# Down projections of a two-layer streaming-encoder trunk: seven block products in place of eight for part of the weight chunks

## The chip, the cores and the metric

The kernel runs on one core of one Trainium2 chip. The metric is the device time of one execution in microseconds (us), the median of several runs. The engines are TensorE (PE in the rows, PEld its weight loads), VectorE (DVE), ScalarE (ACT), GpSimd (POOL) and the DMA queue of SyncE (SPq).

## What is computed

Two post-norm layers over 256 tokens with a model width of 2048: attention or a convolution module, then a gated ConvFFN of width 5632. The change lies in the last product of the ConvFFN, the down projection, once in each layer (`down0`, `down1`):

```python
def conv_ffn(h, w_up, dw, w_down):
    u = causal_depthwise_conv(h @ w_up, dw)
    gate, val = jnp.split(u, 2, axis=-1)
    return (jax.nn.silu(gate) * val) @ w_down      # (256 x 5632) @ (5632 x 2048)
...
        x = layer_norm(ALPHA * x + y, norm_g[i, 0], norm_b[i, 0])
        y = conv_ffn(x, ffn_w_up[i], ffn_dw[i], ffn_w_down[i])
        x = layer_norm(ALPHA * x + y, norm_g[i, 1], norm_b[i, 1])
```

## The kernel before, in words

**Products in three parts.** Every fp32 operand is kept as a rounded high part and the low rest, and each block product is three matmuls: high by high, high by low, low by high (`product`, `rows_chunk`). Weights come from memory in chunks of 128 x 1024 fp32 into a ring of four slots, `raw`. ScalarE rounds a chunk into `w_hi` (`round_hi`), VectorE subtracts and writes `w_lo` (`take_lo`), and TensorE uses the two. Four chunks, one for each slot, are a turn.

**Down projection.** The 2048 output columns are done in two halves of 1024. A half is 44 chunks of 128 rows of `w_down`, so eleven turns, 0 to 10. Per chunk TensorE makes four block products: two token blocks of 128 by two column blocks of 512, into PSUM banks 0 to 3, twelve matmuls of 512 columns. The last turn goes by bank (`half_end`): banks 0 and 1 are finished first, then 2 and 3, so that VectorE can add them to `x` while TensorE goes on.

**What waits for what.** The load of a slot's next chunk waits for `lo_ready` (VectorE has taken the low part). `round_hi` waits until the load has landed and until TensorE is done with the slot's last chunk (`chunks_done`). `take_lo` waits for `round_hi`, TensorE for `take_lo`. Each engine goes through its instructions in the order written.

**Around it.** In turn 3 of the first half VectorE also brings the gain and bias of the last norm into `x` (`residual_piece`, sixteen operations of 512 columns). At each half's end `norm_dve` adds the banks to `x` (`add_bank`) and takes statistics (`stat`); after the second half the mean and deviation of token block 0 and then of token block 1 follow (`deviation`), ScalarE centres block 0, and TensorE transposes the result for the next layer. After `down1` the two token blocks are finished on ScalarE and GpSimd (block 0) and on VectorE (block 1), and stored.

**Up projection.** Its loop has 22 groups of 256 hidden columns; VectorE makes the gated value (`up`) and ScalarE and VectorE split it into `hT`, the left operand of the down projection.

Of the kernel before, what the change touches and what calls it, by code (L numbers as in the profile page):

```python
# [26 lines left out]
ACT = mybir.ActivationFunctionType  # L27
# [36 lines left out]
BEHIND_GLU = 6  # L64
HALF_UNITS = NKV * TT // 2


# [15 lines left out]
def trunk(nc, x_in, wq, wk, wv, wo, sinks, w_in, conv_dw, conv_g, conv_b, w_out, w_up, ffn_dw, w_down,  # L83
          norm_g, norm_b, rope, out):
    with ExitStack() as ctx:
        def sem(name):
            return ctx.enter_context(nc.semaphore(name))
# [39 lines left out]
        newton = put("newton", [P, 3, TT], F32)  # L127
        shift = put("shift", [P, TT], F32)
        turned = put("turned", [P, 2, 2, T], F32)
        CROSS_AT = place[0]  # L130
# [32 lines left out]
        products = at("products", [P, max(ACT_TAPS), T], F32, HT_AT + 16384)  # L163
        added = at("added", [P, T], F32, HT_AT + 24576)

        norm_rows = at("norm_rows", [P, P], F32, HT_AT)
# [131 lines left out]

        def halves(pe, name, src, kt, free, done, src_ready=None):

            with pe.Fori(0, 2) as h:
                one_half(pe, name, src, kt, h, free, done, src_ready)

# [126 lines left out]
        ffn = [Group("_up0"), Group("_up1")]  # L430
        in_free = sem("in_free")
        gate_products = sem("gate_products")
        sigmoids, glu_done, pads_made = sem("sigmoids"), sem("glu_done"), sem("pads_made")
# [10 lines left out]

        def ffn_act(a, l, g, b, t0):
# [12 lines left out]
            splits(a, turn + 3, [1])  # L458
            a.wait_ge(s.gated, g + 2)
            nc.scalar.activation(hT[:, bass.ds(g * 2, 2), 0:T], up[:, 0], ACT.Copy).then_inc(s.hi, 1)  # L460
            splits(a, turn + 3, [2, 3])
            splits(a, turn + 4, [0, 1, 2])
# [7 lines left out]

        def ffn_dve(v, l, g, b, t0):

# [8 lines left out]
            for j in range(FW):  # L481
                for n, (side, m) in enumerate(tiles):
# [8 lines left out]
                    else:  # L491
# [6 lines left out]
            v.wait_ge(s.taps, (g + 1) * NT + 1)  # L498
            nc.vector.tensor_tensor(up[:, 0], act[:], conv[:, 1], ALU.mult).then_inc(s.gated, 1)
            splits(v, turn + 3, [1])  # L500
            v.wait_ge(s.gated, g + 2)
            v.wait_ge(s.hi, g + 2)
            h = hT[:, bass.ds(g * 2, 2), :]
            nc.vector.tensor_tensor(h[:, :, T:2 * T], up[:, 0], h[:, :, 0:T].bitcast(F32), ALU.subtract
                                    ).then_inc(s.lo, 1)
            splits(v, turn + 3, [2, 3])
            splits(v, turn + 4, [0, 1, 2])


# [78 lines left out]
        def add_bank(v, n, name, kt, h, b):  # L588

            s = norms[n]  # L590
            tok, c = b // 2, h * 2 + b % 2
            cols = x[:, tok, c * BANK:(c + 1) * BANK]
            bank_complete(v, s, name, kt, h, b)
            nc.vector.scalar_tensor_tensor(out=cols, in0=cols, scalar=ALPHA, in1=ps[:, b, :],
                                           op0=ALU.mult, op1=ALU.add).then_inc(s.summed, 1)
# [156 lines left out]

        def half_phase(eng, name, kt, after_half, update=None, done=RING):


            n = kt // RING
            for h in range(2):
                first = TURN[name] + h * n
                at = done if h == 0 else RING
                turn = first + at // RING  # L760
                if at % RING:
                    splits(eng, turn, range(at % RING, RING))
                    turn += 1
                if update is not None and h == 1 and done == kt:
                    for c in range(2, 4):
                        splits(eng, turn, [c - 2])
                        update(c)
                    splits(eng, turn, range(2, RING))
                    eng.wait_ge(res, 2 * 16)
                    turn += 1  # L770
                if update is not None and h == 0 and done < kt:
                    if done == RING:
                        splits(eng, turn)
                        turn += 1

                    for c in range(RING):
                        update(c)
                        splits(eng, turn, [c])
                    turn += 1
                split_turns(eng, turn, first + n - turn)  # L780
                after_half(h, first + n)
# [198 lines left out]
        def _(a):  # L980
# [115 lines left out]
            def norm_act(n):  # L1096

                def after(h, turn):
                    s = norms[n]
                    if h == 0:  # L1100
                        splits(a, turn)
                        nc.scalar.preload_act_table(ACT.Sqrt)
                        if n == 3:
                            a.wait_ge(ffn[1].free, 4 + KF - 2)
                            a.wait_ge(rows_landed[3], 32)
                            for c in range(4):
                                nc.scalar.activation(ps[:, 4 + c, :], rows[:, 0, c * BANK:(c + 1) * BANK], ACT.Copy,
                                                     scale=-0.5).then_inc(gain_kept, 1)
                        return
                    if n < 3:  # L1110
                        splits(a, turn, [0])
# [30 lines left out]
            def ffn_phase(l):  # L1142
                t0 = TURN[f"up{l}"]
                splits(a, t0 + 1, [RING - 1])
                splits(a, t0 + 2, range(RING - 1))
                with a.Fori(0, KF // 4) as pair:
                    for b in range(2):
                        ffn_act(a, l, pair * 2 + b, b, t0)

            ffn_phase(0)  # L1150
            half_phase(a, "down0", KF, norm_act(1), done=11)
            a.wait_ge(chunks_done, TURN["w_in"] * RING)
# [16 lines left out]
            for i, ks in enumerate(S_STEPS):  # L1169
# [18 lines left out]
            half_phase(a, "w_out", KD, norm_act(2), done=KD)  # L1188
            ffn_phase(1)

            half_phase(a, "down1", KF, norm_act(3), done=11)


        @block.vector
        def _(v):
            for s in (ffn[0].taps, ffn[0].gated, ffn[0].lo, ffn[1].taps, ffn[1].gated, ffn[1].lo,
                      norms[0].summed, norms[1].summed, norms[2].summed, norms[3].summed):
                v.sem_inc(s, 1)
# [214 lines left out]
            def ffn_phase(l):  # L1413
                t0 = TURN[f"up{l}"]
                splits(v, t0 + 1, [RING - 1])
                splits(v, t0 + 2, range(RING - 1))
                with v.Fori(0, KF // 4) as pair:
                    for b in range(2):
                        ffn_dve(v, l, pair * 2 + b, b, t0)

            ffn_phase(0)
            half_phase(v, "down0", KF, norm_dve(1, "down0", KF, in_free),
                       update=lambda c: residual_piece(v, 0, c), done=11)
            nc.vector.memset(glu[:, :, 0:CW - 1], 0.0).then_inc(pads_made, 1)
# [65 lines left out]
            for c in range(2):  # L1490
                residual_piece(v, 1, c)
            v.wait_ge(res, 16 + 8)
            half_phase(v, "w_out", KD, norm_dve(2, "w_out", KD, ffn[1].free),
                       update=lambda c: residual_piece(v, 1, c), done=KD)
            ffn_phase(1)
            def finish(c):
# [4 lines left out]
                                               ).then_inc(second_out, 1)  # L1501
            half_phase(v, "down1", KF, norm_dve(3, "down1", KF), update=lambda c: residual_piece(v, 2, c),
                       done=11)

# [19 lines left out]
        def _(pe):  # L1524
# [169 lines left out]
            pe.wait_ge(ffn[0].free, 4 + KF - 2)  # L1694
            halves(pe, "down0", hT, KF, norms[1].summed, norms[1].bank_done, (ffn[0].lo, FFN_STEP))

# [125 lines left out]
            pe.wait_ge(ffn[1].free, 4 + KF - 2)  # L1822
            halves(pe, "down1", hT, KF, norms[3].summed, norms[3].bank_done, (ffn[1].lo, FFN_STEP))

# [34 lines left out]
```

## Time and profile before

| | us |
|---|---|
| median of 3 runs (2048.3 to 2049.04) | 2048.43 |
| span of the profiled execution | 2046.5 |
| TensorE busy in the span | 2025.9 |
| VectorE busy | 1430.0 |
| ScalarE busy | 997.8 |
| `down0`: first to last matmul's end | 761.3 to 1000.8 |
| `down1`: first to last matmul's end | 1795.1 to 2034.6 |

The span runs from the first to the last instruction of one profiled execution; that execution has no other time of its own, and the median of the runs lies 1.9 us above the span. Busy times overlap between engines. The matmul rows have modelled ends, longer than the distance to the next one, so what a matmul takes is read from the distance of starts.

### The profile page before, as it was taken

The numbers are of one execution on the slowest core, as the hardware profiler recorded it, in microseconds if no ns is written. First come the engines' busy times: TensorE is split into PE (matmuls) and PEld (weight loads), VectorE is DVE, ScalarE is ACT, GpSimd is POOL, SyncE is SP. The second block draws the span as 40 slices with busy tenths as digits, with TensorE's granted clock in tenths as the row PEclk, the third lists the DMA queues.
The fourth block names the chain that finished last, engine by engine and source line by source line (L and its number), as shares of the span: only waits on it lengthen the run. The fifth ranks groups of instructions, "written<-read, shape, count | busy, mean of one in ns | idle before, by whom it ended". The sixth has DMA issues, their size and how long they took to land.

```text
span 2046.5 us, 35947 instructions
## 1 busy us (share of the span) xinstructions
PE 2025.9 (99%) x11440; PEld 1747.8 (85%) x11440; DVE 1430.0 (70%) x2231; ACT 997.8 (49%) x1327; POOL 215.9 (11%) x134
## 2 busy tenths in 40 slices
PE   9999999999999999999999999999999999999997
PEld 8877888888888888888899988888888888888886
DVE  5477687777677777454699998777777677774545
ACT  4455464444445444343566665645444444434432
POOL 1000000000000000000199940000000000000001
PEclk9999999999999999999999999999999999999999
DMA  7533556656656666555466655555665655676553
GB/s 265 190 128 130 196 155 198 192 174 197 193 184 187 198 200 224 194 192 192 134 188 183 184 178 196 167 182 187 199 186 180 201 185 178 194 258 221 190 193 131
DMA packets 346328, 383.79 MB, mean 188 GB/s; under 512 B 23151, under 2 KB 269471, under 8 KB 345201
## 3 DMA queue, kind: packets, MB, share of 16 engines
q1 hardware_dynamic: 344320, 373.12, 56.8%
q0 software_dynamic: 1360, 7.34, 0.9%
q10 hardware_dynamic: 576, 2.36, 0.3%
q8 instruction: 46, 0.75, 0.1%
q14 instruction: 26, 0.21, 0.0%
HBM read 380.24 MB, written 2.10 MB: 187 GB/s over the span
## 4 chain that ended last, share of the span: by engine, by line
PE 96%; DVE 2%; ACT 1%; issue 0%; DMA 0%; POOL 0%; ACTq 0%; POOLq 0%; DVEq 0%
PE ps L350 32%; PE ps L346 16%; PE ps L248 11%; PE ps L249 11%; PE ps L250 11%; PE ps L1719 8%; PE ps L263 1%; PE ps L265 1%; PE ps L264 1%; PE ps L686 0%; PE ps L1620 0%; PE ps L1631 0%; PE ps L1647 0%; PE ps L321 0%; DVE w_lo L216 0%
## 5 line engine op out<-in xcount | busy, mean ns | idle before, releaser
L216 DVE TENSOR_TENSOR w_lo<-raw,w_hi 128x1024 fp32r<-128x1024 f32 x636 | 775.5, 1223 | 488.5 <-ACT w_hi L211 483.6
L211 ACT ACTIVATE w_hi<-raw 128x1024 fp32r<-128x1024 f32 x704 | 744.0, 1059 | 685.3 <-PE ps L250 320.4
L350 PE MATMUL ps<-xT,w_hi 128*128 128x512 f32 x2800 | 960.7, 394 | 0.0
L346 PE MATMUL ps<-xT,w_lo 128*128 128x256 f32 x2800 | 749.7, 277 | 0.0
L350 PEld LDWEIGHTS ps<-xT,w_hi 128*128 128x128 f32 x2800 | 513.2, 188 | 107.2
L346 PEld LDWEIGHTS ps<-xT,w_lo 128*128 128x128 f32 x2800 | 525.9, 188 | 14.9
L248 PE MATMUL ps<-w_hi,hT 128*128 128x512 f32 x828 | 324.1, 391 | 0.0
L250 PE MATMUL ps<-w_hi,hT 128*128 128x512 f32 x828 | 322.4, 389 | 0.0
L249 PE MATMUL ps<-w_lo,hT 128*128 128x512 f32 x828 | 322.3, 389 | 0.0
L1719 PE MATMUL ps<-xT,w_hi 128*128 128x256 f32 x1024 | 186.7, 284 | 1.6 <-DVE xT L716 1.4
L248 PEld LDWEIGHTS ps<-w_hi,hT 128*128 128x128 f32 x828 | 155.4, 188 | 34.6 <-issue 1.4
L250 PEld LDWEIGHTS ps<-w_hi,hT 128*128 128x128 f32 x828 | 155.4, 188 | 32.6
L249 PEld LDWEIGHTS ps<-w_lo,hT 128*128 128x128 f32 x828 | 155.5, 188 | 31.4
L1719 PEld LDWEIGHTS ps<-xT,w_hi 128*128 128x128 f32 x1024 | 160.3, 192 | 2.6 <-DVE xT L716 2.1
L938 POOL TENSOR_TENSOR w_lo<-raw,w_hi 128x1024 fp32r<-128x1024 f32 x62 | 147.5, 2413 | 16.0 <-DVE xT L716 16.0
L568 DVE SCALAR_TENSOR_TENSOR ps<-glu,conv_taps,ps 128x256 f32<-128x256 f32 x363 | 144.9, 482 | 1.3 <-ACT ps L531 1.3
L1719 PE MATMUL ps<-xT,w_lo 128*128 128x256 f32 x512 | 144.4, 283 | 0.0
L493 DVE SCALAR_TENSOR_TENSOR conv<-up,ffn_taps,conv 128x254 f32<-128x254 f32 (+1 forms) x352 | 142.5, 476 | 0.0
L457 ACT ACTIVATE act<-conv 128x512 f32<-128x512 f32 x44 | 27.9, 634 | 165.6 <-DVE conv L493 165.6
L396 POOL DMA_DIRECT2D rows<-in_norm_g_dram x2 | 1.1, 568 | 987.1 <-PE ps L350 987.1
L1719 PEld LDWEIGHTS ps<-xT,w_lo 128*128 128x128 f32 x512 | 98.0, 192 | 0.0
L467 DVE TENSOR_TENSOR up<-cross,ps 128x512 f32<-128x512 f32 x88 | 56.6, 685 | 51.1 <-ACT cross L451 51.1
(194 smaller groups left out, 1414.6 us busy)
## 6 DMA issues: line engine op xcount, KB each, us to landing
raw<-in_ffn_w_up_dram SPq DMA_DIRECT2D x704, 256.0 KB, 3.1
raw<-in_ffn_w_down_dram SPq DMA_DIRECT2D x352, 256.0 KB, 3.3
raw<-in_conv_w_in_dram SPq DMA_DIRECT2D x128, 256.0 KB, 3.1
raw<-in_attn_wq_dram SPq DMA_DIRECT2D x64, 256.0 KB, 3.3
raw<-in_attn_wo_dram SPq DMA_DIRECT2D x64, 256.0 KB, 3.3
raw<-in_conv_w_out_dram SPq DMA_DIRECT2D x64, 256.0 KB, 3.4
raw<-in_attn_wk_dram SPq DMA_DIRECT2D x16, 256.0 KB, 5.3
raw<-in_attn_wv_dram SPq DMA_DIRECT2D x16, 256.0 KB, 3.5
```

The lines of the kernel that those rows point to most:

```text
L211: nc.scalar.activation(w_hi[:, slot, :], raw[:, slot, :], ACT.Copy).then_inc(hi_ready, 1)
L216: v.tensor_tensor(w_lo[:, slot, :], raw[:, slot, :], w_hi[:, slot, :].bitcast(F32), ALU.subtract).then_inc(lo_ready, 1)
L248: nc.tensor.matmul(ps[:, bank, :], hi, wh, start=(first and j == 0), stop=False)
L249: nc.tensor.matmul(ps[:, bank, :], hi, wl, start=False, stop=False)
L250: mm = nc.tensor.matmul(ps[:, bank, :], lo, wh, start=False, stop=(last and j == len(products) - 1))
L346: nc.tensor.matmul(ps[:, bank, 0:T], wl, xT[:, k, 0:T], start=False, stop=False, skip_group_check=True)
L350: mm = nc.tensor.matmul(ps[:, bank, :], wh, xT[:, k, :], start=(k == 0), stop=(k == KD - 1), skip_group_check=True)
L467: nc.vector.tensor_tensor(up[:, side], cross[:, side], ps[:, 4 * b + 2 * side:4 * b + 2 * side + 2, 0:T], ALU.add).then_inc(s.free, 1)
L493: nc.vector.scalar_tensor_tensor(out=conv[:, side, m, j:T], in0=up[:, side, m, 0:T - j], scalar=tap, in1=conv[:, side, m, j:T], op0=ALU.mu ...
L568: nc.vector.scalar_tensor_tensor(out=o if j == n - 1 else halves[i], in0=glu[:, u % 2, j:j + T], scalar=conv_taps[:, u, j:j + 1], in1=halv ...
L938: nc.gpsimd.tensor_tensor(w_lo[:, slot, :], raw[:, slot, :], w_hi[:, slot, :].bitcast(F32), ALU.subtract).then_inc(lo_ready, 1)
L1719: mm = nc.tensor.matmul(ps[:, 2 * (u % 2) + side, 0:T], w[:, q, col:col + P], xT[:, k, columns], start=(k == 0 and of_w == of_x), stop=(k ...
```

## The change

In turns 4 to 9 of each half (`FORMS_FROM`, `FORMS_TO`), the chunks in slots 2 and 3 are multiplied together. The left side is a 2 x 2 matrix of blocks (two token blocks by two row chunks), the right side one too (two row chunks by two column blocks). In place of eight block products there are seven, of sums of blocks. In the up projection, in the groups that feed these chunks, VectorE writes the left sums (`forms`, `make_forms`) in place of the gated value and its split. In the form turns ScalarE and VectorE split seven left forms and three right sums, and VectorE makes the right sums from `raw` and overwrites one block of `raw` with the fourth. Seven accumulators are used: banks 0 and 1 and 2 take three of the products directly, banks 4 to 7 take the others, and `correct` adds these to `x` with their signs at each half's end. `add_bank` then adds banks 0 to 3 plainly, since `correct` has scaled `x`. ScalarE's last-norm copy of the gain to banks 4 to 7 moves from the end of `down1`'s first half to the end of its second.

```diff
+        def form_pair(pe, l, h, r):
...
+            pe.wait_ge(forms_split, h * N_FORMS + (n + 1))
...
+            pe.wait_ge(lo_ready, chunks + 3)
+            form_product(0, buffer, w_hi[:, 2, 0:BANK], w_lo[:, 2, 0:BANK], 0, False, False)
+            form_product(5, buffer, w_hi[:, 2, BANK:CE], w_lo[:, 2, BANK:CE], 1, False, False
+                         ).then_inc(chunks_done, 1)
+            pe.wait_ge(lo_ready, chunks + 4)
+            form_product(1, buffer, w_hi[:, 3, 0:BANK], w_lo[:, 3, 0:BANK], 4, first, last)
+            form_product(3, buffer, w_hi[:, 3, BANK:CE], w_lo[:, 3, BANK:CE], 6, first, last
+                         ).then_inc(chunks_done, 1)
+            pe.wait_ge(sums_split, h * N_FORMS + (n + 1))
+            form_product(2, buffer, sums_hi[:, 0], sums_lo[:, 0], 7, first, last)
+            form_product(4, buffer, sums_hi[:, 1], sums_lo[:, 1], 5, first, last)
+            form_product(6, buffer, sums_hi[:, 2], sums_lo[:, 2], 2, False, False).then_inc(pair_done, 1)
...
+        def make_forms(v, l, g, turn):
...
+            nc.vector.tensor_tensor(form(0, 2), act[:, :, 0:P], conv[:, 1, :, 0:P], ALU.mult).then_inc(s.hi, 1)
+            nc.vector.tensor_tensor(form(6, 2), act[:, :, P:T], conv[:, 1, :, P:T], ALU.mult).then_inc(s.gated, 1)
...
+            nc.vector.tensor_tensor(form(2), form(7), form(6), ALU.subtract).then_inc(formed[l], 1)
+            nc.vector.tensor_tensor(form(3), form(1), form(7), ALU.subtract)
...
+            nc.vector.tensor_tensor(form(4), form(1), form(2), ALU.subtract).then_inc(formed[l], 1)
...
+            nc.vector.tensor_tensor(form(5), form(0), form(4), ALU.subtract).then_inc(s.lo, 1)
...
+        def forms_act(a, l, turn, r, i):
...
+            splits(a, turn, [0, 1])
+            if i >= 2:
+                a.wait_ge(pair_done, i - 1)
...
+            nc.scalar.activation(forms_hi[:, i % 2], forms[:, 8 * g:8 * g + 7, :], ACT.Copy).then_inc(forms_rounded, 1)
+            splits(a, turn, [2])
+            a.wait_ge(column_sum, i + 1)
+            splits(a, turn, [3])
+            if i >= 1:
+                a.wait_ge(pair_done, i)
+            a.wait_ge(sums_made, 3 * (i + 1))
+            nc.scalar.activation(sums_hi[:], sums[:], ACT.Copy).then_inc(sums_rounded, 1)
...
+        def forms_dve(v, l, turn, r, i):
...
+            splits(v, turn, [0, 1])
+            v.wait_ge(raw_landed[2], turn * 32 + 32)
+            v.wait_ge(raw_landed[3], turn * 32 + 32)
...
+        def correct(v, h, i):
...
+            v.wait_ge(pair_done, (i + 1) * N_FORMS)
+            at_ = i * CORRECTIONS + 1
+            for to, bank in ((x11, p1), (x12, r6), (x21, p1), (x22, r6)):
+                nc.vector.scalar_tensor_tensor(out=to, in0=to, scalar=ALPHA, in1=bank, op0=ALU.mult, op1=ALU.add
+                                               ).then_inc(corrected, 1)
+            for n, (to, bank, op, after) in enumerate((
+                    (x12, p1, ALU.subtract, 2), (x21, r6, ALU.subtract, 3), (x22, p1, ALU.subtract, 4),
+                    (x12, r5, ALU.add, 5), (x21, p7, ALU.add, 6), (x22, r5, ALU.add, 7), (x22, p7, ALU.subtract, 10))):
+                v.wait_ge(corrected, at_ + after)
+                nc.vector.tensor_tensor(to, to, bank, op).then_inc(corrected, 1)
```

VectorE's instructions after the change at turn 4 of the first half of `down0`. Lines are those of the changed kernel: L228 is `take_lo`, L879 to L884 make the right sums, L887 and L891 take the low parts of forms and sums. The first row is the end of turn 3 and the two chunks in slots 0 and 1 of turn 4.

```order
L228 TENSOR_TENSOR w_lo<-raw,w_hi 128x1024 [waits hi_ready] x3
L879 TENSOR_TENSOR sums<-raw 128x512 [waits raw_landed3,raw_landed2]
L880 TENSOR_TENSOR raw<-raw 128x512
L882 TENSOR_TENSOR sums<-sums,raw 128x512 [waits sums_made]
L884 TENSOR_TENSOR sums<-sums,raw 128x512 [waits sums_made]
L887 TENSOR_TENSOR forms_lo<-forms,forms_hi 128x896 [waits forms_rounded]
L228 TENSOR_TENSOR w_lo<-raw,w_hi 128x1024 [waits hi_ready] x2
L891 TENSOR_TENSOR sums_lo<-sums,sums_hi 128x1536 [waits sums_rounded]
```

Before, a turn there is four `take_lo` and nothing else; now six more operations stand among them, four of them ahead of the `take_lo` of slot 2.

VectorE's instructions before the change at the end of the first half of `down0` (L594 is `add_bank`, L600 `stat`; a half's loop over turns ends just ahead of it):

```order
L594 SCALAR_TENSOR_TENSOR x<-x,ps 128x512 [waits bank_done1] x2
L600 BN_STATS stats<-x 128x6 [waits summed1] x2
L216 TENSOR_TENSOR w_lo<-raw,w_hi 128x1024 [waits hi_ready]
L594 SCALAR_TENSOR_TENSOR x<-x,ps 128x512 [waits bank_done1]
L216 TENSOR_TENSOR w_lo<-raw,w_hi 128x1024 [waits hi_ready]
L594 SCALAR_TENSOR_TENSOR x<-x,ps 128x512 [waits chunks_done]
```

and after it (L903 and L909 are `correct`, L677 is `add_bank`, L685 `stat`; the first row is turn 10's four `take_lo`):

```order
L228 TENSOR_TENSOR w_lo<-raw,w_hi 128x1024 [waits hi_ready] x4
L903 SCALAR_TENSOR_TENSOR x<-x,ps 128x512 [waits pair_done]
L903 SCALAR_TENSOR_TENSOR x<-x,ps 128x512 x3
L909 TENSOR_TENSOR x<-x,ps 128x512 [waits corrected] x7
L677 TENSOR_TENSOR x<-x,ps 128x512 [waits corrected,bank_done1] x2
L685 BN_STATS stats<-x 128x6 [waits summed1] x2
L228 TENSOR_TENSOR w_lo<-raw,w_hi 128x1024 [waits hi_ready]
L677 TENSOR_TENSOR x<-x,ps 128x512 [waits corrected,bank_done1]
L228 TENSOR_TENSOR w_lo<-raw,w_hi 128x1024 [waits hi_ready]
L677 TENSOR_TENSOR x<-x,ps 128x512 [waits corrected,chunks_done]
```

Eleven operations of 512 columns have come in ahead of the first `add_bank`. The same eleven stand ahead of the second half's adds.

## Rows read from the trace of the kernel before

**Rows 1.** The page: busy time (share) x instructions; share of the chain that ended last.

```profile
PE 2025.9 (99%) x11440; PEld 1747.8 (85%) x11440; DVE 1430.0 (70%) x2231; ACT 997.8 (49%) x1327; POOL 215.9 (11%) x134
PE 96%; DVE 2%; ACT 1%; issue 0%; DMA 0%; POOL 0%; ACTq 0%; POOLq 0%; DVEq 0%
```

**Rows 2.** Waits within 760 to 1000 us: total us, times, longest us.

```profile
ACT w_hi L211 <- PE ps L250: 123.0, 75, 1.7
DVE w_lo L216 <- ACT w_hi L211: 104.7, 72, 1.6
```

**Rows 3.** Stretches, `down0` and `down1`: length, then busy (instructions) per engine, granted clock, DMA.

```profile
761.30:1000.80 239.50, 239.50 (x1057) 197.99 (x1055) 129.57 (x136) 96.26 (x96) 3.60 (x4) 1.00 0.58 198
1795.10:2034.60 239.50, 239.50 (x1057) 197.97 (x1055) 129.71 (x138) 97.11 (x98) 2.77 (x5) 1.00 0.57 198
```

**Rows 4.** Timeline of TensorE (start, us, engine, line): first and last of `down0`'s 1056 matmuls.

```profile
761.28 0.39 PE L248 MATMUL ps<-w_hi,hT 128*128 128x512 f32 x1
...
1000.43 0.39 PE L265 MATMUL ps<-w_hi,hT 128*128 128x512 f32 x1
```

**Rows 5.** Groups by line and shape: busy us, mean ns of one, idle before.

```profile
L216 DVE TENSOR_TENSOR w_lo<-raw,w_hi 128x1024 fp32r<-128x1024 f32 x636 | 775.5, 1223 | 488.5 <-ACT w_hi L211 483.6
L211 ACT ACTIVATE w_hi<-raw 128x1024 fp32r<-128x1024 f32 x704 | 744.0, 1059 | 685.3 <-PE ps L250 320.4 <-PE ps L350 250.4 <-PE ps L265 46.8
L460 ACT ACTIVATE hT<-up 128x512 f32 x44 | 27.9, 634 | 11.0 <-DVE up L499 11.0
```

**Rows 6.** Timeline of VectorE in turns 2 to 4 of `down0`'s first half.

```profile
784.40 1.23 DVE L216 TENSOR_TENSOR w_lo<-raw,w_hi 128x1024 fp32r<-128x1024 f32 x1 [1.55 <-ACT w_hi L211]
785.54 1.28 DVE L744 SCALAR_TENSOR_TENSOR x<-x,rows 128x512 f32<-128x512 f32 x2
...
787.95 1.22 DVE L216 TENSOR_TENSOR w_lo<-raw,w_hi 128x1024 fp32r<-128x1024 f32 x1
...
798.59 3.49 DVE L216 TENSOR_TENSOR w_lo<-raw,w_hi 128x1024 fp32r<-128x1024 f32 x3
```

**Rows 7.** Tile `raw`, 780 to 810 us: its DMAs from issue to landing.

```profile
DMA to landing us min/median/max: 2.7/3.3/5.2
```

**Rows 8.** Timeline of a steady stretch of `down0`: a chunk's end, its slot's next split.

```profile
861.70 0.39 PE L250 MATMUL ps<-w_hi,hT 128*128 128x512 f32 x1
862.13 1.06 ACT L211 ACTIVATE w_hi<-raw 128x1024 fp32r<-128x1024 f32 x1 [1.60 <-PE ps L250]
863.22 1.23 DVE L216 TENSOR_TENSOR w_lo<-raw,w_hi 128x1024 fp32r<-128x1024 f32 x1 [1.44 <-ACT w_hi L211]
```

**Rows 9.** Timelines of VectorE, ScalarE, TensorE at the end of `down0`.

```profile
994.74 0.69 DVE L594 SCALAR_TENSOR_TENSOR x<-x,ps 128x512 f32<-128x512 f32 x1 [2.38 <-PE ps L265]
995.46 0.69 DVE L600 BATCH_NORM_STATS2 stats<-x 128x6 f32<-128x512 f32 x1
...
999.21 0.69 DVE L594 SCALAR_TENSOR_TENSOR x<-x,ps 128x512 f32<-128x512 f32 x1 [0.35 <-DVE rstd L622]
999.93 0.69 DVE L600 BATCH_NORM_STATS2 stats<-x 128x6 f32<-128x512 f32 x1
1000.86 0.69 DVE L594 SCALAR_TENSOR_TENSOR x<-x,ps 128x512 f32<-128x512 f32 x1 [0.23 <-PE ps L265]
...
1000.53 1.51 ACT L650 ACTIVATE x<-x,shift,rstd 128x512 f32<-128x512 f32 x2
...
1001.38 1.36 PE L686 MATMUL ps<-ident,x 128*128 128x128 f32 x8 [0.56 <-ACT x L650]
```

**Rows 10.** Timelines of VectorE and GpSimd at the end of `down1`.

```profile
2028.54 0.69 DVE L594 SCALAR_TENSOR_TENSOR x<-x,ps 128x512 f32<-128x512 f32 x1 [2.38 <-PE ps L265]
...
2032.90 0.68 DVE L594 SCALAR_TENSOR_TENSOR x<-x,ps 128x512 f32<-128x512 f32 x1
...
2034.66 0.69 DVE L594 SCALAR_TENSOR_TENSOR x<-x,ps 128x512 f32<-128x512 f32 x1 [0.35 <-PE ps L265]
...
2043.22 0.42 DVE L1520 TENSOR_TENSOR x<-ps,rows 128x256 f32<-128x256 f32 x1
...
2042.49 0.72 POOL L975 TENSOR_TENSOR x<-x,rows 128x256 f32<-128x256 f32 x1
```

**Rows 11.** Timeline of VectorE in one group of the up projection.

```profile
503.71 0.68 DVE L499 TENSOR_TENSOR up<-act,conv 128x512 f32<-128x512 f32 x1
...
510.06 1.22 DVE L216 TENSOR_TENSOR w_lo<-raw,w_hi 128x1024 fp32r<-128x1024 f32 x1 [1.49 <-ACT w_hi L211]
```

More of the change, by code:

```diff
@@ L297, in one_half, with form_product @@
             half_end(pe, name, src, kt, h, done, src_ready, order)
-        def halves(pe, name, src, kt, free, done, src_ready=None):
-            with pe.Fori(0, 2) as h:
-                one_half(pe, name, src, kt, h, free, done, src_ready)
+        def form_product(form, buffer, wh, wl, bank, first, last):
+            hi, lo = forms_hi[:, buffer, form], forms_lo[:, buffer, form]
+            nc.tensor.matmul(ps[:, bank, :], hi, wh, start=first, stop=False)
+            nc.tensor.matmul(ps[:, bank, :], hi, wl, start=False, stop=False)
+            return nc.tensor.matmul(ps[:, bank, :], lo, wh, start=False, stop=last)
@@ new lines, in down @@
+        def down(pe, l, free, done):
+            name, src_ready = f"down{l}", (ffn[l].lo, FFN_STEP)
+            with pe.Fori(0, 2) as h:
+                for k in range(KF - RING):
+                    r, slot = k // RING, k % RING
+                    if FORMS_FROM <= r < FORMS_TO and slot >= 2:
+                        if slot == 2:
+                            form_pair(pe, l, h, r)
+                        continue
+                    source_wait(pe, src_ready, k)
+                    rows_chunk(pe, h * (KF // RING) + (TURN[name] + r), slot, hT, four_parts(k), k == 0,
+                               False, lambda b: pe.wait_ge(free, h * (b + 1) + 1))
+                end = range(KF - RING, KF)
+                order = [(bank, k) for bank in (0, 1) for k in end[:-1]] + [(bank, end[-1]) for bank in (0, 1)]
+                order += [(bank, end[0]) for bank in (2, 3)] + [(bank, k) for bank in (2, 3) for k in end[1:]]
+                half_end(pe, name, hT, KF, h, done, src_ready, order)
@@ L751, in residual_piece, with out_phase @@
                                         ).then_inc(res, 1)
-        def half_phase(eng, name, kt, after_half, update=None, done=RING):
-            n = kt // RING
+        def out_phase(eng, after_half, update=None):
+            n = KD // RING
             for h in range(2):
[L758 to L773, printed above, removed]
-                        turn += 1
-                    for c in range(RING):
[L777 to L780, printed above, removed]
@@ new lines, in out_phase @@
+                first = TURN["w_out"] + h * n
+                if h == 1:
+                    turn = first + 1
+                    if update is not None:
+                        for c in range(2, 4):
+                            splits(eng, turn, [c - 2])
+                            update(c)
+                        splits(eng, turn, range(2, RING))
+                        eng.wait_ge(res, 2 * 16)
+                        turn += 1
+                    split_turns(eng, turn, first + n - turn)
@@ L1145, in ffn_phase @@
                 splits(a, t0 + 2, range(RING - 1))
-                with a.Fori(0, KF // 4) as pair:
-                    for b in range(2):
-                        ffn_act(a, l, pair * 2 + b, b, t0)
+                for of, to in FORM_RANGES:
+                    with a.Fori(of, to) as pair:
+                        for b in range(2):
+                            ffn_act(a, l, pair * 2 + b, b, t0, of == FORMS_FROM and b == 1)
             ffn_phase(0)
-            half_phase(a, "down0", KF, norm_act(1), done=11)
+            down_phase(a, 0, norm_act(1))
             a.wait_ge(chunks_done, TURN["w_in"] * RING)
@@ L1416, in ffn_phase @@
                 splits(v, t0 + 2, range(RING - 1))
-                with v.Fori(0, KF // 4) as pair:
-                    for b in range(2):
-                        ffn_dve(v, l, pair * 2 + b, b, t0)
+                for of, to in FORM_RANGES:
+                    with v.Fori(of, to) as pair:
+                        for b in range(2):
+                            ffn_dve(v, l, pair * 2 + b, b, t0, of == FORMS_FROM and b == 1)
             ffn_phase(0)
-            half_phase(v, "down0", KF, norm_dve(1, "down0", KF, in_free),
-                       update=lambda c: residual_piece(v, 0, c), done=11)
+            down_phase(v, 0, norm_dve(1, "down0", KF, in_free), lambda c: residual_piece(v, 0, c))
             nc.vector.memset(glu[:, :, 0:CW - 1], 0.0).then_inc(pads_made, 1)
@@ L1694, in _ @@
             pe.wait_ge(ffn[0].free, 4 + KF - 2)
-            halves(pe, "down0", hT, KF, norms[1].summed, norms[1].bank_done, (ffn[0].lo, FFN_STEP))
+            down(pe, 0, norms[1].summed, norms[1].bank_done)
             def c_turn(i):
```

126 lines of the change are left out of this document (102 added, 24 removed).

## The prediction

> **What bounds the kernel now.** I read the page first: TensorE is busy 99% of the span and is 96% of the chain that ended last [rows 1]. So only two things count: how many matmuls there are, and whether TensorE is ever made to wait. The stretches of the two down projections say the same more closely: TensorE is busy for all of 239.5 us, at a granted clock of 1.00, while VectorE has 129.6 us of work and ScalarE 96.3 [rows 3]. From the first start to the last start of `down0` there are 1055 steps in 239.15 us [rows 4], so a matmul of 512 columns costs 226.7 ns. A block product is three (0.68 us), a chunk twelve (2.72 us), a turn 48 (10.88 us). The waits show who follows whom: ScalarE waits for TensorE before nearly every chunk, VectorE for ScalarE [rows 2]. TensorE waits for neither. Their lead comes from the timeline: a chunk's last matmul ends at 861.70 + 0.39, ScalarE starts at 862.13 (0.04 later), VectorE at 863.22 (0.03 after ScalarE's end) [rows 8]. So `w_lo` of a slot is ready 0.04 + 1.06 + 0.03 + 1.23 = 2.36 us after the slot came free, and is used 3 x 2.72 = 8.16 us after that: a cushion of about 5.7 us.
>
> **What is removed.** One block product in each form turn: 3 matmuls x 6 turns x 2 halves x 2 layers = 72, at 226.7 ns each: 16.3 us. A form turn is then 45 matmuls or 10.20 us. It has about as many waits on TensorE as a turn had, all for things ready in time (below), so I add nothing for them. The new matmuls have the old shape, 512 columns against 128 x 128.
>
> The row gives 226.7 ns a matmul [rows 4]. The Trainium skill, TensorE: Matmul & The Clock Gate, "Back-to-back issue gap", has two figures for this width: N/2.4 + 2.5 ns, about 216, for a single matmul, and some 131 ns sustained. By the first the 72 would be worth 15.5 us, by the second 9.4. The trace agrees with neither; the nearer one changes the sum by 0.8 us.
>
> **What is added on VectorE and ScalarE in a form turn.** Durations overlap, so occupancy is the distance of starts: 1.14 us for 1024 columns (784.40 to 785.54), 0.60 for 512 (four operations from 785.54 to 787.95) [rows 6]. The slope between them is 1.055 ns a column. So 896 columns take 1.00 and 1536 take 1.68 us. A dependent pair of 512-column operations starts 0.72 apart (994.74, 995.46) [rows 9]. A form turn on VectorE is four `take_lo` 4.56, four sums 3 x 0.60 + 0.72 = 2.52, low part of forms 1.00, low part of sums 1.68: together 9.76 us against TensorE's 10.20. It is 96% full but not the bound. ScalarE, by its rows of 1.06 and 0.63 us for 1024 and 512 columns [rows 5], has 4 x 1.06 + 0.95 + 1.49 = 6.7 us.
>
> Does it come in time? Let S be the end of the matmuls of the turn before. ScalarE and VectorE reach the next turn's slot 0 at S + 2.72 + 0.04 + 1.06 + 0.03 = S + 3.85 and slot 1 at S + 6.57, so VectorE, which waits there for TensorE, goes on: `take_lo` of slot 1 at 6.57, sums at 7.71, 8.31, 8.91, 9.63, low forms 10.23, slot 2 at 11.23, slot 3 at 12.37, low sums 13.51, free at 15.2. The next turn starts at S + 10.20. Its slot 2 is wanted 5.3 us after that and ready at 2.3, slot 3 wanted at 6.6 and ready at 3.4, the sums wanted at 8.0 and ready at 13.51 + 1.76 - 10.20 = 5.1. The cushion is 2.9 us, and the order repeats itself each turn. In the first half it begins late: `residual_piece` in turn 3 leaves VectorE behind, its three `take_lo` from 798.59 end at 802.08 [rows 6]. Slot 3 of turn 4 can only be loaded after the first of these (799.8), lands at 799.8 + 3.3 [rows 7] = 803.1, and the low sums are ready about 810.9. TensorE starts turn 4 at 761.28 + 64 x 3 x 0.2267 = 804.8 and wants them at 812.8: a cushion of 1.9, which grows by 0.4 a turn. So the form turns hide all of it.
>
> The loads have a loop of their own: from slot 3's landing VectorE needs 0.60 + 0.60 + 0.72 + 0.60 + 1.00 + 1.14 + 1.23 = 5.9 us to free slot 3 again, and the next landing comes 3.3 us later [rows 7]: 9.2 us, under 10.20.
>
> **In the up projection** the forms replace two operations of 512 columns (1.20 us) by two of 256 and four of 128, by the slope 0.66 + 4 x 0.20 and some dependent waits, about 2 us. It is in 12 of 44 groups, and VectorE has 1.5 us idle before each later `take_lo` of a group [rows 11]. I cost it at nothing. If that idle time were gone, it would be 12 x 0.8 = 10 us.
>
> **What is added at each half's end.** Let T be the end of turn 9. Before, T = 1000.82 - 10.88 = 989.94, and the first `add_bank` stands at T + 4.80, right after bank 0 is complete [rows 9]. After, slot 3 of turn 10 is free at T - 10.20 + 8.16 = T - 2.04 (three products of sums still follow), so its `take_lo` starts at T - 0.91 and `correct` at T + 0.23. Eleven operations of 0.60, the last but the first of its dependents 0.72 behind, as is the first add: 0.23 + 9 x 0.60 + 0.72 + 0.72 = T + 7.07 for the first `add_bank`. It is 2.27 us later than before. PSUM as a source costs nothing more (0.69 like the others [rows 9]).
>
> First halves (two): adds at 7.07 and 7.67, statistics at 8.27 and 8.87, `take_lo` of slot 0 at 9.47, ready at 10.70; the next half wants it at 10.72. The add of bank 3 is done at 13.03 and wanted at 12.76. I take 0.35 us each, 0.7 in all.
>
> End of `down0`: the row chain from first add to third add is 999.21 - 994.74 = 4.47 [rows 9], so the third stands at T + 11.54, the fourth 1.34 behind at 12.88, where it stood at 10.92: 1.96 later. The first token block's centring (1000.53) and the first transposes (1001.38) are 2.27 later. The layer restarts about 2.1 us late.
>
> End of `down1`: from first to third add 4.36 us [rows 10], so fourth add at T + 12.77 against 10.92: VectorE's last operation 1.85 later. GpSimd's last goes with token block 0, 2.27 later. Their old ends are 2043.64 and 2043.21 [rows 10], so the new ones agree at 2045.5: 1.9 us. The gain's copy on ScalarE, four of 0.6 us, falls into its idle time ahead of the first root.
>
> **Sum.** -16.3 + 0.7 + 2.1 + 1.9 = -11.6. The span goes from 2046.5 to 2034.9; with the same 1.9 us around it as now, the median is 2036.8.
>
> Bounds. The half ends hang on `correct`: it could start no earlier than T, so at best they cost 1 us less in all. If every operation took its whole duration (0.69) instead of 0.60, it is 1 us later at each of four ends, 4 us in all. Form turns: at best 226.7 ns as taken; at worst each of the three new waits of a turn (forms, slot 3's half-length step, sums) costs the 0.04 us seen from a semaphore to its follower [rows 8], 24 x 3 x 0.04 = 2.9 us.
>
> **The rivals.**
> 1. VectorE's whole durations count, not the distance of starts. Then a form turn is 4 x 1.23 + 4 x 0.69 + 1.09 + 1.76 + 0.1 = 10.6 us, 0.4 over TensorE's. Six turns eat 2.4 us of cushion, TensorE still doesn't stall there, but VectorE reaches `correct` about 1.6 us later and `correct` itself is 1 us longer: 4 x 2.6 = 10 us. The median would be near 2047. Against it: the five operations from 784.40 on keep the shorter distance [rows 6]. Chance 7%.
> 2. TensorE pays for the waits inside a form turn (the worst case above, and a little at the pair's start): 2.5 to 4 us, 2039.5 to 2041. For it: the waits are now half a chunk apart. Against: no wait of TensorE on ready data shows in the stretches. Chance 12%.
> 3. Slower: loads land late. VectorE now reads slots 2 and 3 of `raw` before it frees them, four sums ahead, so the loop of landings above is 5.9 + landing time. It passes 10.20 at a landing of 4.3 us. At 5.2, the longest in rows 7, it is 11.1: 0.9 a turn, 5.4 over a half, of which the cushion holds 2.9, and `correct` comes up to 3 us later: (2.5 + 3) x 4 = 22 us, the median 2059. It decides for slower from a landing of about 4.8 as the usual one. The two loads of slots 2 and 3 are now issued 1.14 us apart, which speaks for it; a DMA share of 0.58 and a median of 3.3 [rows 3, 7] against. Chance 5%.
> 4. The half ends are cheaper, or the first halves free: 2035 to 2036. It is inside the likeliest case's range.
>
> **How the numbers follow.** The likeliest case has 74%, its own range 2035.3 to 2038.5. With rival 2 the range reaches 2040.5, and holds 84%. 2% is left for what I don't see. A measurement here can tell 0.2%, 4.1 us. Faster by more (under 2044.3): the likeliest case, rival 2 and a part of rival 1: 0.89. Same: the most of rival 1: 0.05. Slower: rival 3 and a part of the rest: 0.06.
>
> **What the changed profile should show.** 11368 matmuls. Form turns of 10.2 us with TensorE never idle. VectorE nearly full in them, with a short wait ahead of `take_lo` of slot 1 alone. The low sums some 2.9 us ahead of their product. `correct` from T + 0.2, the first add at T + 7.1. The restart after `down0` 2 us later against T, and the last operations 1.9 later. If TensorE waits inside form turns, or the first add stands much behind T + 7.1, I am wrong in the way of a rival.

## The result: slower by a third of a per cent, against a forecast of 0.57% faster

The changed kernel takes 2055.89 us, median of 5 runs (2054.14 to 2057.6); before 2048.43. The ratio is 1.0035 with a 95% interval of 1.0023 to 1.0047. The forecast was 2036.8, range 2035.0 to 2040.5. The profiled execution has a span of 2054.6 us where I had worked out 2034.9: 19.7 us to explain.

The page of the kernel after, the lines that answer to [rows 1] (busy time and instructions; share by engine of the chain that ended last):

```profile
PE 2019.1 (98%) x11368; PEld 1736.1 (84%) x11368; DVE 1577.0 (77%) x2467; ACT 1043.2 (51%) x1363; POOL 215.7 (11%) x134
PE 80%; DVE 12%; DMA 4%; issue 2%; ACT 1%; SPq 1%; POOL 1%; POOLq 0%; ACTq 0%; DVEq 0%
```

The 72 matmuls are gone (11440 to 11368). But the chain, 96% TensorE before, now runs through VectorE, SyncE and the loads for a fifth of the span. The chain of waits of the kernel after, 819 to 836 us, in `down0`'s first half (start, us, what), shows how:

```profile
818.56 2.28 DVE w_lo L228 x2
...
820.86 0.10 SPq L216
...
821.05 0.33 SPq L216
...
821.58 3.19 DMA raw<-in_ffn_w_down_dram
824.77 0.77 issue
825.54 0.69 DVE sums L879
826.23 0.60 DVE raw L880
826.84 0.61 DVE sums L882
...
827.47 0.69 DVE sums L884
828.16 1.00 DVE forms_lo L887
829.17 2.28 DVE w_lo L228 x2
...
832.18 3.19 DMA raw<-in_ffn_w_down_dram
835.38 0.47 issue
835.85 0.69 DVE sums L879
```

It is a closed loop and TensorE is not in it: VectorE frees slot 3, SyncE issues its two DMAs, they land, VectorE makes the sums, takes the low parts, and frees slot 3 again. From the end of `take_lo` of slot 3 (820.84) to the next first sum (825.54) it takes 4.7 us. It is 0.7 us until the second DMA is issued (821.58). The chain gives only 3.19 us to that DMA and calls the next 0.77 "issue", but by the landing times of tile `raw` the two DMAs issued in 821 to 822 us, those of slot 3, took

```profile
DMA to landing us min/median/max: 3.6/3.7/3.9
```

The second is the one of 3.9: 821.58 + 3.9 is 825.5, right at the first sum. In the five turns it takes 4.0, 3.9, 3.6, 4.4 and 3.6 us, and each time the first sum starts about 0.1 us behind it. I had put 3.3 for all of it. The other turns of this half read the same off VectorE's timeline:

```profile
804.22 0.69 DVE L879 TENSOR_TENSOR sums<-raw 128x512 f32<-128x512 f32 x1 [1.81 <-DMA raw<-in_ffn_w_down_dram]
...
814.93 0.69 DVE L879 TENSOR_TENSOR sums<-raw 128x512 f32<-128x512 f32 x1 [0.88 <-issue]
...
846.93 0.69 DVE L879 TENSOR_TENSOR sums<-raw 128x512 f32<-128x512 f32 x1 [1.25 <-issue]
...
857.29 0.69 DVE L879 TENSOR_TENSOR sums<-raw 128x512 f32<-128x512 f32 x1 [0.52 <-issue]
...
870.27 2.48 DVE L903 SCALAR_TENSOR_TENSOR x<-x,ps 128x512 f32<-128x512 f32 x4
872.66 4.40 DVE L909 TENSOR_TENSOR x<-x,ps 128x512 f32<-128x512 f32 x7
877.16 1.29 DVE L677 TENSOR_TENSOR x<-x,ps 128x512 f32<-128x512 f32 x2
```

Five turns from 804.22 to 857.29, 10.6 us each, with VectorE idle ahead of the sums. TensorE needs 10.2. At the half's end the lateness comes due. TensorE's timeline there, and the stretches 879 to 885 us (length, busy of each engine, granted clock, DMA share and GB/s):

```profile
878.62 0.39 PE L277 MATMUL ps<-w_hi,hT 128*128 128x512 f32 x1
880.90 0.49 PE L260 MATMUL ps<-w_hi,hT 128*128 128x512 f32 x1 [1.90 <-DVE w_lo L228]
```

```profile
879.00:881.00 2.00, 0.10 (x2) 0.10 (x1) 2.00 (x4) 1.98 (x3) 0.00 (x0) 1.00 0.01 4
881.00:883.00 2.00, 2.00 (x6) 1.60 (x7) 2.00 (x3) 1.00 (x1) 0.00 (x0) 0.60 0.38 104
883.00:885.00 2.00, 2.00 (x6) 1.55 (x6) 2.00 (x4) 0.00 (x0) 0.00 (x0) 0.54 0.74 265
```

T, the end of turn 9, is 879.01 (the modelled end of the half's last matmul) less 10.88 of matmuls and 0.65 of waiting inside the last turn, 867.5. `correct` starts at T + 2.8 where I had 0.2, and the first add stands at T + 9.7 where I had 7.1. The next half starts after a step of 2.28 us instead of 0.23. And then the granted clock is down to 0.5 to 0.6, near the lower of its two levels (1.2 GHz in place of 2.4), for some 3.5 us: a matmul takes 0.43 in place of 0.23, about 1.6 us more. TensorE waits inside the form turns and the first add stands late, the two signs by which I had said I would know that I was wrong.

The first half of `down1` is the worst. Timelines of TensorE, VectorE and GpSimd there, and the landing of tile `raw` in 1836 to 1852 us:

```profile
1847.94 0.80 PE L314 MATMUL ps<-w_hi,forms_hi 128*128 128x512 f32 x1 [3.37 <-DVE w_lo L228]
...
1843.12 0.69 DVE L879 TENSOR_TENSOR sums<-raw 128x512 f32<-128x512 f32 x1 [6.89 <-issue]
...
1833.12 0.53 POOL L1116 DMA_DIRECT2D rows<-in_norm_g_dram x1 [35.86 <-DVE x L835]
```

```profile
DMA to landing us min/median/max: 3.2/6.1/9.2
```

GpSimd starts to load the last norm's rows, 2 MB, at 1833.12, right when `residual_piece` is done. The load of turn 4's slot 3 stands among them, VectorE is idle for 6.9 us, TensorE for 3.4. The kernel before had this too, in 1828 to 1850 us:

```profile
DMA to landing us min/median/max: 2.8/5.8/9.3
```

but there TensorE did not wait. A load was wanted only by ScalarE and VectorE for the split, and from freeing a slot to TensorE's next use of it there were 5.7 + 10.9 us, less 2.4 for the split: some 14 us, by my estimate, against 9.3.

By halves (start of one to start of the next, or to the last start): before 119.69, 119.46, 119.68, 119.48. After 119.58, 117.73, 125.85, 117.72, where my sum had 115.96, 115.38, 115.95, 115.40. So 3.6, 2.4, 9.9 and 2.3 us were lost, 18.2 in all, and 1.5 more outside the halves: 0.1 between `down0` and `down1`, 1.4 behind `down1`.

### The profile page after: what moved, and what is told of

Same layout as the page of the kernel before. It is cut to its first block, busy times and chain, and to the rows that moved or that the text cites. A ratio compares the mean times of both kernels' runs of the same rounds, so it can differ in the third digit from the quotient of the medians.

```text
span 2054.6 us, 35854 instructions
## 1 busy us (share of the span) xinstructions
PE 2019.1 (98%) x11368; PEld 1736.1 (84%) x11368; DVE 1577.0 (77%) x2467; ACT 1043.2 (51%) x1363; POOL 215.7 (11%) x134
## 4 chain that ended last, share of the span: by engine, by line
PE 80%; DVE 12%; DMA 4%; issue 2%; ACT 1%; SPq 1%; POOL 1%; POOLq 0%; ACTq 0%; DVEq 0%
PE ps L404 32%; PE ps L400 16%; PE ps L1868 8%; PE ps L260 7%; PE ps L262 6%; PE ps L261 6%; DMA raw<-in_ffn_w_down_dram 4%; DVE w_lo L228 4%; DVE forms_lo L887 1%; DVE x L909 1%; DVE sums L884 1%; DVE sums L879 1%; SPq L216 1%; DVE sums L882 1%; DVE raw L880 1%
## 5 line engine op out<-in xcount | busy, mean ns | idle before, releaser
L228 DVE TENSOR_TENSOR w_lo<-raw,w_hi 128x1024 fp32r<-128x1024 f32 x636 | 771.5, 1223 | 333.7 <-ACT w_hi L223 325.6
L260 PE MATMUL ps<-w_hi,hT 128*128 128x512 f32 x636 | 251.4, 395 | 4.0 <-DVE w_lo L228 4.0
L262 PE MATMUL ps<-w_hi,hT 128*128 128x512 f32 x636 | 249.3, 392 | 0.0
L261 PE MATMUL ps<-w_lo,hT 128*128 128x512 f32 x636 | 249.1, 392 | 0.0
L260 PEld LDWEIGHTS ps<-w_hi,hT 128*128 128x128 f32 x636 | 120.3, 189 | 32.2 <-issue 6.2
L262 PEld LDWEIGHTS ps<-w_hi,hT 128*128 128x128 f32 x636 | 120.0, 189 | 25.6
L261 PEld LDWEIGHTS ps<-w_lo,hT 128*128 128x128 f32 x636 | 120.3, 189 | 24.8
```

Source lines behind the costliest of these rows:

```text
L228: v.tensor_tensor(w_lo[:, slot, :], raw[:, slot, :], w_hi[:, slot, :].bitcast(F32), ALU.subtract).then_inc(lo_ready, 1)
L260: nc.tensor.matmul(ps[:, bank, :], hi, wh, start=(first and j == 0), stop=False)
L261: nc.tensor.matmul(ps[:, bank, :], hi, wl, start=False, stop=False)
L262: mm = nc.tensor.matmul(ps[:, bank, :], lo, wh, start=False, stop=(last and j == len(products) - 1))
```

## Experiments

Two theories of the form turns: the landing loop above, and my rival 1, VectorE's sheer work. Beside them the late rows, and the corrections at the half ends.

**Low parts first.** In `forms_dve` the slots are freed ahead of the low part of the forms.

```diff
+            splits(v, turn, [2, 3])
             v.wait_ge(forms_rounded, i + 1)
             g = 2 * r + 1
             nc.vector.tensor_tensor(forms_lo[:, i % 2], forms[:, 8 * g:8 * g + 7, :], forms_hi[:, i % 2].bitcast(F32),
                                     ALU.subtract).then_inc(forms_split, 1)
-            splits(v, turn, [2, 3])
             v.wait_ge(sums_rounded, i + 1)
```

> One edit to the changed kernel: in a form turn VectorE takes the low parts of slots 2 and 3 ahead of the low part of the forms, so the slots are freed 1.0 us earlier after their landing. Theory of the landing loop (landing of slot 3, four sums, low forms, two low parts, two DMA issues, landing again, 10.6 us a turn in the changed kernel's trace): the loop falls to 9.6 us, under TensorE's 10.20, the form turns of down0 no longer fall behind, the stall of 2 us at the first half's end goes and with it the stretch at half clock behind it; down1 keeps its stall at the first form turn, from the late rows. 2045 to 2049 us. Rival, VectorE's own occupancy is too long: its sum of work is unchanged, so the time stays at 2056.

2046.83 us, ratio to before 0.9993 (0.9984 to 1.0003). The time is inside the expectation, and the same operations in another order are worth 9 us against the changed kernel. Timeline of VectorE:

```profile
814.01 0.69 DVE L879 TENSOR_TENSOR sums<-raw 128x512 f32<-128x512 f32 x1
...
823.76 0.69 DVE L879 TENSOR_TENSOR sums<-raw 128x512 f32<-128x512 f32 x1
...
833.59 0.68 DVE L879 TENSOR_TENSOR sums<-raw 128x512 f32<-128x512 f32 x1
```

The first turns are now 9.8 us, and VectorE is not idle ahead of the sums: it is bound by its own work, which is the 9.76 that I had worked out. Later it has caught up and waits for ScalarE, which waits for TensorE. What is left is the rows, one wait of TensorE of 4.6 us in `down1`, and 2.6 us of idle time at the end of `down0`, where the corrections are.

**Rows late.**

```diff
             pool.wait_ge(res, 3 * 16)
+            pool.wait_ge(chunks_done, (TURN["down1"] + KF // RING + 1) * RING)
```

> One edit to the changed kernel: GpSimd loads the last norm's rows (2 MB) when down1's second half has begun, not in turn 4 of its first half. Theory: these 2 MB share the DMA engines with the load of the slots that the first form turn reads, 9 us from issue to landing, and TensorE's idle of 3.4 us and the half clock after it come from that. They go, about 5 us, and down1's first half looks like down0's, with its stall at the end: 2049 to 2052 us. Rival, the stall is the landing loop's own: no change, 2056.

2051.22 us, ratio 1.0013 (1.0004 to 1.0023): 4.7 us less than the changed kernel by the medians. The ten runs scatter, from 2047.82 to 2053.58, and the trace is of the fastest. In it the longest landing of `raw` in 1828 to 1845 us is 5.2 us in place of 9.2, and the first half of `down1` takes 120.3 us in place of 125.9. VectorE's wait ahead of the first sums in `down1` falls from 6.9 to 1.8 us:

```profile
1836.66 0.69 DVE L879 TENSOR_TENSOR sums<-raw 128x512 f32<-128x512 f32 x1 [1.84 <-issue]
```

**Both.**

> Both edits, the low parts first and the rows late. If the landing loop and the rows are the whole of what the prediction missed, its sum holds: 16.3 us fewer matmuls, 0.7 us at two half ends, 2.1 and 1.9 us at the ends of the layers: 2036.8 us, 2035.5 to 2038.5, with a granted clock of 1.00 through both down projections. If form turns or the corrections cost more than I worked out by themselves, it stays above 2040.

2041.07 us, ratio 0.9960 (0.9946 to 0.9975). It is 14.8 us under the changed kernel and 4.3 above my sum, outside the range of the expectation. On top of the low parts first the late rows are worth 5.8 us. TensorE no longer waits in the form turns, and the half ends are where I had put them. At the end of the first half of `down0` T is 867.52, and `correct` and the first add start at T + 0.2 and T + 7.1 (timeline of VectorE):

```profile
867.72 2.48 DVE L903 SCALAR_TENSOR_TENSOR x<-x,ps 128x512 f32<-128x512 f32 x4
...
874.61 1.28 DVE L677 TENSOR_TENSOR x<-x,ps 128x512 f32<-128x512 f32 x2
```

The granted clock is 1.00 through both down projections, as expected. But behind `down0` TensorE is idle for 2.6 us, as the corrections make it, and the clock falls after that (timeline of TensorE, then stretches 998 to 1002 us):

```profile
997.64 1.78 PE L771 MATMUL ps<-ident,x 128*128 128x128 f32 x8 [2.59 <-ACT x L735]
```

```profile
998.00:1000.00 2.00, 1.95 (x11) 1.71 (x10) 1.65 (x8) 1.83 (x4) 1.31 (x1) 0.61 0.00 1
1000.00:1002.00 2.00, 2.00 (x12) 2.00 (x11) 0.74 (x2) 0.16 (x1) 0.00 (x0) 0.54 0.66 193
```

With the low parts first alone TensorE was idle at the same place for as long, and the clock stayed:

```profile
997.13 1.36 PE L771 MATMUL ps<-ident,x 128*128 128x128 f32 x8 [2.58 <-ACT x L735]
```

```profile
998.00:1000.00 2.00, 2.00 (x20) 1.96 (x19) 1.72 (x7) 1.67 (x3) 0.81 (x1) 1.00 0.00 0
```

From `down0`'s last matmul to `down1`'s first it is 796.3 us there and 797.9 with both edits.

**One operation more inside the loop, and one outside.** Both on the changed kernel.

```diff
+            nc.vector.tensor_tensor(sums[:, 0], b11, b12, ALU.add).then_inc(extra, 1)
+            v.wait_ge(extra, i + 1)
             nc.vector.tensor_tensor(sums[:, 0], b11, b12, ALU.add).then_inc(sums_made, 1)
```

```diff
             v.wait_ge(sums_rounded, i + 1)
+            nc.vector.tensor_tensor(sums_lo[:, 0], sums[:, 0], sums_hi[:, 0].bitcast(F32), ALU.subtract
+                                    ).then_inc(extra, 1)
+            v.wait_ge(extra, i + 1)
             nc.vector.tensor_tensor(sums_lo[:], sums[:], sums_hi[:].bitcast(F32), ALU.subtract
```

> The changed kernel with one operation more in each form turn: the first right sum is made twice, the second after the first, so 0.72 us more of VectorE between the landing of slot 3 and the freeing of slots 2 and 3. Theory of the landing loop: a form turn goes from 10.6 to 11.3 us, 24 x 0.7 = 17 us less what cushion the second halves have (some 2 us each), so 13 to 17 us above the changed kernel: 2069 to 2073. Rival, VectorE's total work is the bound: 24 x 0.7 = 17 us too; the next run tells the two apart.

> The changed kernel with the same 0.7 us more of VectorE in each form turn, but behind the freeing of the slots: the low part of the first sum is taken once by itself ahead of the whole. Theory of the landing loop: VectorE is idle 0.5 to 1.3 us ahead of the sums of each turn but the first, waiting for the landing, and the extra work goes into that idle time: at most 2 us above the changed kernel, 2056 to 2058. Rival, VectorE's total work is the bound: as dear as in the loop, 13 to 17 us.

Inside the loop: 2073.13 us, ratio 1.0124 (1.0108 to 1.0139), 17.2 above the changed kernel, 24 times 0.72 (the expectation had 13 to 17). Outside: 2055.54 us, ratio 1.0034 (1.0021 to 1.0048), the changed kernel's time. The same 0.7 us of VectorE costs its full price in one place and nothing in the other. Timelines of VectorE, with the operation inside the loop:

```profile
828.56 0.69 DVE L880 TENSOR_TENSOR sums<-raw 128x512 f32<-128x512 f32 x1 [0.77 <-issue]
...
839.67 0.69 DVE L880 TENSOR_TENSOR sums<-raw 128x512 f32<-128x512 f32 x1 [0.54 <-issue]
```

and outside:

```profile
825.58 0.68 DVE L880 TENSOR_TENSOR sums<-raw 128x512 f32<-128x512 f32 x1
...
831.38 0.69 DVE L892 TENSOR_TENSOR sums_lo<-sums,sums_hi 128x512 fp32r<-128x512 f32 x1
...
836.04 0.69 DVE L880 TENSOR_TENSOR sums<-raw 128x512 f32<-128x512 f32 x1
```

The two pairs of rows are turns of 11.1 and 10.5 us. Over the form turns of this half the distances are 11.1 to 11.7 us inside the loop, after a first one of 13.1, and 10.5 to 11.0 outside, 10.6 on average, as in the changed kernel. Outside, nearly all idle time ahead of the sums has gone (0.41 us is left, in one turn). That settles the form turns: the loop, not VectorE's work. Had VectorE's work alone filled 10.6 us, as in rival 1, the second version would have had turns of 11.3.

**Corrections left out.** The version with both edits, without the seven later operations of `correct`, so those parts of the result are missing.

```diff
-            for n, (to, bank, op, after) in enumerate((
...
+            v.wait_ge(corrected, at_ + 4)
+            v.sem_inc(corrected, 7)
```

> The version with both edits and six form turns, with seven of the eleven correction operations left out at each half's end (their parts of the result are missing). My step at the half ends says the first add then stands where it stood before the change, bound by bank 0, so 0.7 + 2.1 + 1.9 = 4.7 us go, and with TensorE's shorter idle at the end of down0 the half clock there too (1.4 us in that version's profile): 2035 to 2036.5. If the corrections cost nothing at the ends, 2041 stays.

2034.83 us, ratio 0.9934 (0.9921 to 0.9948): 6.2 us less than with them. I had 4.7 for them and 1.4 for the clock; the time is 0.2 below the range. The restart after `down0` is at the distance of before, 0.94 us from the last matmul's start, and the clock stays:

```profile
994.10 0.39 PE L277 MATMUL ps<-w_hi,hT 128*128 128x512 f32 x1
995.04 1.36 PE L771 MATMUL ps<-ident,x 128*128 128x128 f32 x8 [0.56 <-ACT x L735]
```

**Five form turns, corrections ahead of the last turn, and behind it.** Turns 4 to 8, with both edits; `down_phase` of the first:

```diff
-FORMS_FROM, FORMS_TO = 4, 10
+FORMS_FROM, FORMS_TO = 4, 9
...
-                split_turns(eng, first + FORMS_TO, n - FORMS_TO)
+                split_turns(eng, first + FORMS_TO, 1)
                 if eng is not SPLIT["act"]:
                     correct(eng, h, i)
+                split_turns(eng, first + FORMS_TO + 1, n - FORMS_TO - 1)
```

The second keeps the change's order. In both, the double buffer of the forms goes by the turn's number.

> Both edits and five form turns (4 to 8) in place of six, with the corrections ahead of the splits of the last turn. 12 matmuls x 5... that is 60 fewer in all, 13.6 us, and the first add of each half's end stands where it stood before the change, so the ends cost nothing: 2048.4 - 13.6 = 2034.8 us, 2034 to 2036.5. If the corrections' place does not matter, it is slower than the version with six form turns, by the 12 matmuls or 2.7 us.

> Both edits and five form turns, but with the corrections where the change has them, behind the last turn's splits. Against the version with five form turns and the corrections ahead of the last turn it loses the 4.7 us of the half ends, if my step at the ends holds, but the pairs are now done a whole turn earlier and the corrections still start only after the last split, at T + 2 or so: 2040 to 2043. If their place does not matter, 2037.

Ahead: 2036.98 us, ratio 0.9943 (0.9929 to 0.9957), 2.2 us above the expectation, outside its range, and the best of all complete versions, 11.4 under the kernel before. Behind: 2053.09 us, ratio 1.0025 (1.0015 to 1.0035), far outside the expectation of 2040 to 2043. The place alone is worth 16 us. Timeline of VectorE with the corrections ahead:

```profile
863.36 3.68 DVE L228 TENSOR_TENSOR w_lo<-raw,w_hi 128x1024 fp32r<-128x1024 f32 x3
868.53 1.23 DVE L228 TENSOR_TENSOR w_lo<-raw,w_hi 128x1024 fp32r<-128x1024 f32 x1 [1.49 <-ACT w_hi L223]
872.14 1.37 DVE L677 TENSOR_TENSOR x<-x,ps 128x512 f32<-128x512 f32 x2 [2.38 <-PE ps L277]
```

VectorE waits 2.38 us for bank 0 again, as before the change. With them behind, VectorE and, at the end of `down0`, TensorE:

```profile
868.70 1.23 DVE L228 TENSOR_TENSOR w_lo<-raw,w_hi 128x1024 fp32r<-128x1024 f32 x1 [1.55 <-ACT w_hi L223]
869.84 2.47 DVE L903 SCALAR_TENSOR_TENSOR x<-x,ps 128x512 f32<-128x512 f32 x4
...
1002.51 1.75 PE L771 MATMUL ps<-ident,x 128*128 128x128 f32 x7 [4.72 <-ACT x L735]
```

My expectation had the start right and the price wrong. After a plain turn slot 3 comes free only at T, not at T - 2.04, and `correct` starts at T + 2.3 (T is 867.56, 0.04 ahead of ScalarE's last split). Those 2.05 us come on top of a margin that was already zero, at all four ends: 8.2 us beside the 4.7 of my sum. By the traces of the two versions the step to the next half is 2.2 us longer, twice, the stretch from `down0` to `down1` 4.9 us (with the clock's fall after the idle time of 4.72 us) and the one behind `down1` 4.4 us. The second halves take another 2 us, most of it in `down1`, where the clock fell after the longer step.

## Why the prediction was wrong

**The step that failed** is "The loads have a loop of their own", the sum 5.9 + 3.3 = 9.2 us. The 5.9 was right to a tenth. The 3.3 was the median time from a DMA's issue to its landing in a stretch of the kernel before; what the loop has is the time from freeing a slot to having all of it, 4.4 to 5.2 us here. It is 0.7 us until the second of the slot's two DMAs is issued, and then that DMA's own landing, 3.6 to 4.4 us in place of 3.3. So the loop was 10.6 us and not 9.2, over TensorE's 10.20. The four DMAs of slots 2 and 3, now issued within 1.7 us (819.92 to 821.58), took 3.2, 3.5, 3.6 and 3.9 us in this order; before, where each slot's two came about 2.7 us after the last slot's, the median in 810 to 870 us was 3.2 and the longest 4.2. That they hold each other up fits this, but no run moves them apart. I had written that the loop passes TensorE at a landing of 4.3 us and turns the kernel slower at about 4.8. It was rival 3, with a chance of 5%, and its price of 22 us is close to the 19.7 that came. That closeness is in part luck: the rival has the same loss at all four half ends, where 3.6, 2.4, 9.9 and 2.3 us were measured, and it has neither the rows nor the clock. The pair of experiments with one operation more shows it, and the reordering, 9.1 us by the medians, mends it.

**The window of the landings** failed with it. [rows 7] are from `down0`. In `down1` the same turn has the last norm's rows beside it, with landings up to 9.3 us in the trace of before, which I had not looked at since TensorE waited for none of them there. With the rows late, 4.7 us go, or 5.8 where the low parts come first, and the longest landing beside those turns is 5.2 us. The Trainium skill, DMA: Bandwidth & Descriptors, "Issuing engines are not separate DMA queues", says that DMAs of all issuing engines run on the same 16 engines and interleave; the landing of 9.2 us beside GpSimd's rows agrees.

**The clock** was in no term. In the changed kernel TensorE was idle for 1.9, 3.4 and 2.1 us (ahead of 880.90, 1847.94 and 1921.29), and each time its granted clock fell to 0.5 to 0.6 for the 2 to 4 us after: 1.4 to 1.6 us each. The price shows against the trace with the rows late. There TensorE was idle for 1.90 us at 880.85, the clock stayed at 1.00, and `down0`'s second half took 116.3 us in place of 117.7. So of the 2.4 and 2.3 us lost in the second halves 1.4 each are the clock's.

**What is removed** was right: 72 matmuls, but not all of the old price. Matmuls that read the right sums stand 233 ns apart in the version with five form turns, nine in 2.10 us, where the others keep 227. Over 24 pairs that is 1.4 us. It is in the direction of rival 2, but these matmuls are slow one after another and not only behind a wait; why, no run here tells.

**VectorE's work** was right: 9.76 us a turn by my sum, 9.75 and 9.83 where the loop no longer binds. Rival 1 is out. The forms in the up projection cost nothing that shows: `down0` starts at 761.32 in the changed kernel, at 761.28 before.

**The half ends** were right once the form turns are on time: `correct` at T + 0.2 and the first add at T + 7.1 as in my sum, 4.7 us expected, 6.2 measured with the clock's part. But the version with the corrections behind a plain turn shows how little margin my 0.35 us rested on.

**With both faults mended** the sum of the prediction is 4.3 us too good, and 4.8 against the span of the profiled execution. Of the 4.8, 1.4 are the matmuls of the sums, 1.2 lie between `down0` and `down1`, where the clock fell, and 0.7 ahead of `down0`, which the changed kernel with the same up projection does not show. The rest, 1.2 in the halves in small steps and 0.3 behind `down1`, stays open.

## What to carry to other kernels

When a ring slot gets a second reader ahead of the instruction that frees it, write down the loop from freeing to freeing with every issue in it, and take the landing as the time until all of the slot can be used: the issue of its last DMA and that DMA's own landing, not the median of all. Where the chain of a profile puts a wait down to "issue", compare it with the landing times of the tile. Look at the landing times in each place where the new reader stands, above all where the bounding engine waited for none before. Work at a stage's end can be cheaper one turn earlier, where the engine has idle time: here one form turn a half was given up for it, 2.7 us of matmuls, and the kernel was 4.1 us faster all the same.

## What the runs showed of the hardware

The length of TensorE's idle time alone does not tell whether the granted clock falls. After idle times of 1.9 to 2.1 us it fell to about half in some cases (880.90 and 1921.29 in the changed kernel) and stayed at 1.00 in others (880.85 and 1914.32 with the rows late). In the version with the corrections behind a plain turn both happened in one execution, after 2.08 us each: it stayed behind 880.46 and fell behind 1915.93. After 2.6 us at the end of `down0` it fell with both edits and stayed with the low parts first alone; after 3.2 us it stayed in the changed kernel, after 3.4 us (1847.94) it fell. The three idle times over 4 us (4.06, 4.55 and 4.72 in three versions) were all followed by a fall. A matmul of 512 columns took 427 ns at the lower level.

Versions in which TensorE waits more also scatter more: 2054.14 to 2057.6 for the changed kernel, 2036.62 to 2037.42 for five form turns with the corrections ahead. In the ten runs with the rows late the time goes with the mean granted clock: 0.997 in the three fastest (2047.8 to 2049.9 us), 0.994 in the two slowest (2053.3 and 2053.6). So a change that leaves TensorE waits of 2 to 3 us is to be judged by several runs, not by the one that was profiled.
